# Long convolutions: taps of two tiles alternate on VectorE, layer-norm sums in column tiles, statistics per token

## The diff under test

Tiles 0, 1, 2 and 15 are still worked alone; tiles 3 to 14 go in pairs, whose taps alternate on VectorE, one accumulator for each tile, so that one add joins a tile. The ring `up` has four rows. The joins, the gated products and the z products are placed elsewhere in the lists. The sums over channels are made for two tiles at a time: four products of a 32-column stationary matrix (one column of ones), each into its own 32 partitions of one bank. The sums are then copied, transposed so that tokens are on the partitions, and the statistics computed on a few columns; minus the mean and 1/std are spread again by a diagonal matrix times ones. Centring and scaling take two tiles in one instruction. Cut to its core:

```diff
-        up = scratch[:, 0:3 * UPW].rearrange("p (r w) -> p r w", w=UPW)
+        up = scratch[:, 0:4 * UPW].rearrange("p (r w) -> p r w", w=UPW)
-                if c % 4 == 3:
-                    z_group(c // 4)
+                if c in (4, 8, 12, KE - 1):
+                    z_group((c - 1) // 4)
-        Z_BESIDE = {6: 5, 10: 6, 13: 7}
+        Z_BESIDE = {6: 5, 11: 6, 15: 7}
+        TILE_GROUPS = [(0,), (1,), (2,)] + [(c, c + 1) for c in range(3, KE - 1, 2)] + [(KE - 1,)]
+        SIGMOIDS = {0: (1,), 1: (2,), 2: (3, 4)} | {c: (c + 2,) for c in range(3, KE - 2)}
+        SQUARES = {3: (0,), 4: (1, 2)} | {c: (c - 2,) for c in range(5, KE)}
+        SUMS = {8: (0,)} | {2 * q + 7: (q,) for q in range(1, 5)}
+        one_column = cst[:, C_E1 + 15:C_E1 + 47]
...
# ScalarE, behind the last square
-            conf_z(act, n, 4)
+            nc.scalar.activation(l_warm, eps, ACT.Sqrt)
+            act.wait_ge(sqm_done, (j + 1) * (KE // 2))
+            nc.scalar.copy(x_sums, bank[7][:, 0:S]).then_inc(mean_done, 1)
             act.wait_ge(var_done, j + 1)
-            nc.scalar.activation(std[:, 0:S], std[:, 0:S], ACT.Sqrt, bias=eps).then_inc(lstd_done, 1)
+            nc.scalar.activation(l_var, l_var, ACT.Sqrt, bias=eps).then_inc(lstd_done, 1)
...
# VectorE: join of a pair, one add a tile
+                    if len(cs) == 2:
+                        nc.vector.tensor_tensor(yb[:, c, :], acc[gi % 2][:, a, :], accp[:, c % 2, 0, :], ALU.add).then_inc(done, 1)
+                        continue
...
# VectorE: the taps
+            for gi, cs in enumerate(TILE_GROUPS):
...
+                for i in range(TAPS_DVE * len(cs)):
+                    a = i % 2
+                    k, c = (i // 2, cs[a]) if pair else (i, cs[0])
+                    if pair and i == 8:
+                        join(gi - 1)
...
+                    if pair and i == 13 and cs[0] + 2 < KE:
+                        gated(cs[0] + 2)
+                    if pair and i == 32 and cs[0] + 3 < KE:
+                        gated(cs[0] + 3)
...
+                    if c == KE - 1 and i == 6:
+                        join(gi - 1)
...
# VectorE: statistics on a few columns, then two tiles in one instruction
+            dve.wait_ge(stat_tr, j + 1)
+            chain(dve, nc.vector.tensor_reduce(l_sums, sums, AX, ALU.add))
+            chain(dve, nc.vector.tensor_scalar(l_negm, l_sums[:, :, 0], -1.0 / E, None, ALU.mult))
+            chain(dve, nc.vector.tensor_tensor(l_msq, l_negm, l_negm, ALU.mult))
+            nc.vector.scalar_tensor_tensor(l_var, l_sums[:, :, 1], 1.0 / E, l_msq, ALU.mult, ALU.subtract).then_inc(var_done, 1)
+            diagonal(0, l_negm)
+            dve.wait_ge(lstd_done, j + 1)
+            chain(dve, nc.vector.reciprocal(l_rstd, l_var))
+            diagonal(1, l_rstd)
...
+            def centre(q):
+                nc.vector.tensor_tensor(yb[:, 2 * q:2 * q + 2, :], yb[:, 2 * q:2 * q + 2, :], both(3), ALU.add).then_inc(dc_done, 1)
...
# TensorE
-            def sum_of(c):
...
-                mm = nc.tensor.matmul(bank[7][:, 0:S], ones, yb[:, c, :], start=(c == 0), stop=(c == KE - 1))
...
-            def squares_of(c):
...
-                nc.tensor.matmul(bank[6][:, 0:S], ones, sq4[:, c % 4, :], start=(c == 0), stop=(c == KE - 1)).then_inc(sqm_done, 1)
+            def pair_sums(q):
+                pe.wait_ge(conv_done, j * KE + 2 * q + 2)
+                pe.wait_ge(sqd_done, j * KE + 2 * q + 2)
+                srcs = [yb[:, 2 * q, :], yb[:, 2 * q + 1, :], csq[:, 2 * q % 3, :], csq[:, (2 * q + 1) % 3, :]]
+                for i, src in enumerate(srcs):
+                    mm = nc.tensor.matmul(bank[7][32 * i:32 * i + 32, 0:S], one_column, src, start=(q == 0), stop=(q == KE // 2 - 1))
+                mm.then_inc(sqm_done, 1)
+            def stats_turned():
+                pe.wait_ge(mean_done, j + 1)
+                nc.tensor.transpose(bank[6][:, 0:P], x_sums[:, 0:P], ident)
+                nc.tensor.transpose(bank[6][:, P:S], x_sums[:, P:S], ident).then_inc(stat_tr, 1)
+            def spread(i):
+                pe.wait_ge(stat_diag, 4 * j + 2 * i + 2)
+                nc.tensor.matmul(bank[3 - i][:, 0:S], ones, l_diag[i], start=True, stop=True).then_inc(stat_spread, 1)
...
+            proj_T(pe, *n["z"][4])
+            for q in (5, 6, 7):
+                pair_sums(q)
+            proj_T(pe, *n["z"][5], at_k={1: stats_turned, 3: lambda: spread(0), 6: lambda: spread(1)})
+            for i in range(6, 8):
+                proj_T(pe, *n["z"][i])
```

More of the change, by code:

```diff
@@ L177, in program @@
         UPW = TAPS - 1 + S
-        up = scratch[:, 0:3 * UPW].rearrange("p (r w) -> p r w", w=UPW)
-        tmp = scratch[:, 900:900 + 4 * S].rearrange("p (r w) -> p r w", w=S)
-        accp = scratch[:, 1924:1924 + 4 * S].rearrange("p (r a w) -> p r a w", a=2, w=S)
+        up = scratch[:, 0:4 * UPW].rearrange("p (r w) -> p r w", w=UPW)
+        tmp = scratch[:, 1144:1144 + 4 * S].rearrange("p (r w) -> p r w", w=S)
+        accp = scratch[:, 2168:2168 + 4 * S].rearrange("p (r a w) -> p r a w", a=2, w=S)
+        csg = scratch[:, 3192:3192 + 2 * S].rearrange("p (r w) -> p r w", w=S)
+        csq = scratch[:, 3704:3704 + 3 * S].rearrange("p (r w) -> p r w", w=S)
         sg = scratch[:, 2948:2948 + 2 * S].rearrange("p (r w) -> p r w", w=S)
@@ L188, in program @@
         shift = bank[3][:, 0:S]
-        negm, rstd = bank[3][:, 0:S], bank[2][:, 0:S]
         skew = nc.dram_tensor("skew", (HEADS2, COPIES, TABLE), F32, kind="Internal").ap()
@@ L726, in products, with proj_T @@
             return mm
-        def proj_T(pe, g, u, first=False, ph=0, at=None):
+        def proj_T(pe, g, u, first=False, ph=0, at=None, at_k=None):
             b = at if at is not None else take_bank(pe, g)
@@ L744, in proj_T @@
                         mm = nc.tensor.matmul(o, halves[h][1][:, k, :], sqb[:, k, :], start=(k == 0), stop=(k == KD - 1))
+                        if at_k and a == 0 and k in at_k:
+                            at_k[k]()
                         continue
@@ L887, in program @@
             n_["y0"] = y0
-        Z_BESIDE = {6: 5, 10: 6, 13: 7}
+        Z_BESIDE = {6: 5, 11: 6, 15: 7}
         AHEAD_BESIDE = {8: 6, 13: 7}
         OUT_BESIDE = {13: 0, 15: 1}
+        TILE_GROUPS = [(0,), (1,), (2,)] + [(c, c + 1) for c in range(3, KE - 1, 2)] + [(KE - 1,)]
[3 more added lines that the diff above has]
+        one_column = cst[:, C_E1 + 15:C_E1 + 47]
+        x_sums = rr[:, 0:S]
+        l_sums = small[:, 208:212].rearrange("p (b s) -> p b s", b=TB)
+        l_negm, l_msq, l_var, l_rstd = (small[:, 212 + 2 * i:214 + 2 * i] for i in range(4))
+        l_warm = small[:, 220:221]
+        l_diag = [tmp[:, 2 * i:2 * i + 2, :].rearrange("p r w -> p (r w)")[:, 0:S] for i in range(2)]
+        stat_tr, stat_diag, stat_spread = sem("stat_tr"), sem("stat_diag"), sem("stat_spread")
         def z_bank(n, i):
@@ L911, in sigmoid @@
             def sigmoid(c):
-                if c % 4 == 0 and c:
-                    conf_z(act, n, c // 4 - 1)
+                if c in (6, 10, 14):
+                    conf_z(act, n, (c - 6) // 4)
                 g, u = n["vg"][c]
@@ L921, in sigmoid @@
                     act.wait_ge(u_done, j * KE + c - 1)
-                nc.scalar.activation(sg[:, c % 2, :], bank[g % 2][:, S:2 * S], ACT.Sigmoid).then_inc(sg_done, 1)
+                nc.scalar.activation(csg[:, c % 2, :], bank[g % 2][:, S:2 * S], ACT.Sigmoid).then_inc(sg_done, 1)
                 if j == 0 and c == 1:
@@ L931, in square @@
                 act.wait_ge(conv_done, j * KE + c + 1)
-                wait(act, sqm_done, j * KE + c - 3)
-                nc.scalar.activation(sq4[:, c % 4, :], yb[:, c, :], ACT.Square).then_inc(sqd_done, 1)
+                wait(act, sqm_done, j * (KE // 2) + (c - 3) // 2 + 1 if c >= 3 else 0)
+                nc.scalar.activation(csq[:, c % 3, :], yb[:, c, :], ACT.Square).then_inc(sqd_done, 1)
             sigmoid(0)
@@ L939, in conf_act @@
                     if i == TAPS_POOL // 3:
-                        if c + 1 < KE:
-                            sigmoid(c + 1)
-                        else:
+                        for s in SIGMOIDS.get(c, ())[0:1]:
+                            sigmoid(s)
+                        if c == KE - 2:
                             conf_z(act, n, 3)
-                    if i == 2 * TAPS_POOL // 3 and c >= 3:
-                        square(c - 3)
+                        if c == KE - 1:
+                            conf_z(act, n, 4)
+                    if i == 2 * TAPS_POOL // 3:
+                        for s in SIGMOIDS.get(c, ())[1:]:
+                            sigmoid(s)
+                        for s in SQUARES.get(c, ()):
+                            square(s)
                     k = TAPS_DVE + i
@@ L948, in conf_act @@
                     wait(act, tap_done, m - 3)
-                    src = up[:, c % 3, k:k + S]
+                    src = up[:, c % 4, k:k + S]
```

(153 more changed lines are left out.)

## The computation

```python
def layer_norm(x, g, b):
    mu = jnp.mean(x, axis=-1, keepdims=True)
    var = jnp.mean(jnp.square(x - mu), axis=-1, keepdims=True)
    return (x - mu) * lax.rsqrt(var + 1e-6) * g + b

def conformer_conv_mixer(h, w_in, conv_w, conv_b, ln_g, ln_b, w_out):
    val, glu_gate, z = jnp.split(h @ w_in, 3, axis=-1)
    u = val * jax.nn.sigmoid(glu_gate)
    u = causal_depthwise_conv(u, conv_w) + conv_b      # 31 taps, per channel
    u = jax.nn.silu(layer_norm(u, ln_g, ln_b))         # over 2048 channels
    return (u * jax.nn.silu(z)) @ w_out
```

## Where the time went without the edit

| | before |
|---|---|
| median of 3 runs | 1542.19 us |
| profiled execution: own time, span | 1541.97 us, 1540.2 us |
| PE busy | 1510.3 us (98%) |
| PE weight load busy | 1399.5 us (91%) |
| DVE busy | 1039.6 us (68%) |
| ACT busy | 828.4 us (54%) |
| POOL busy | 502.5 us (33%) |
| mean granted TensorE clock | 0.996 |
| chain that ended last | PE 78%, DVE 13%, ACT 4%, issue 2% |

### Its profile

One profiled execution on the slowest core, in us unless ns is written; L12 is line 12 of the kernel. 1 busy time (PEld: TensorE's weight loads), 2 busy tenths in 40 slices (PEclk: granted clock), 3 DMA queues, 4 the chain that ended last, 5 costly groups with the idle time before them and its releaser, 6 DMA issues.

```text
span 1540.2 us, 27235 instructions
## 1 busy us (share of the span) xinstructions
PE 1510.3 (98%) x10457; PEld 1399.5 (91%) x10457; DVE 1039.6 (68%) x2144; ACT 828.4 (54%) x1525; POOL 502.5 (33%) x464
## 2 busy tenths in 40 slices
PE   7999999999999999999999999999999999999998
PEld 6888899998899999999988889989887778999998
DVE  4899966555777786666699998655154557775522
ACT  3766666545665544444466666454255556554442
POOL 0777642433333200000077765165221112000043
PEclk9999999999999999999999999999999999999999
DMA  6464365666654568765444445555641123576563
GB/s 196 137 155 137 120 200 163 218 176 152 130 157 141 165 192 210 192 188 192 137 137 138 139 135 172 168 166 162 175 155 56 56 83 117 169 208 182 159 175 115
DMA packets 325013, 239.54 MB, mean 156 GB/s; under 512 B 18017, under 2 KB 309235, under 8 KB 324884
## 3 DMA queue, kind: packets, MB, share of 16 engines
q1 hardware_dynamic: 312808, 228.70, 51.4%
q10 hardware_dynamic: 12076, 9.09, 2.6%
HBM read 236.02 MB, written 1.75 MB: 154 GB/s over the span
## 4 chain that ended last, share of the span: by engine, by line
PE 78%; DVE 13%; ACT 4%; issue 2%; DMA 1%; POOL 1%; DVEq 0%; SPq 0%; ACTq 0%; POOLq 0%
PE bank L744 16%; PE bank L746 7%; PE bank L747 7%; PE bank L748 7%; PE bank L795 3%; DVE bank L1069 3%; PE bank L797 3%; PE bank L796 3%; PE bank L1545 3%; PE bank L1547 3%; PE bank L1546 3%; DVE wlo L380 2%; PE bank L1199 2%; PE bank L758 2%; PE bank L1308 2%
## 5 line engine op out<-in xcount | busy, mean ns | idle before, releaser
L380 POOL TENSOR_TENSOR wlo<-ring,whi 128x1024 fp32r<-128x1024 f32 (+1 forms) x106 | 255.2, 2414 | 871.1 <-ACT whi L371 871.1
L371 ACT CAST whi<-ring 128x1024 fp32r<-128x1024 f32 (+1 forms) x340 | 341.0, 1020 | 230.2 <-PE bank L748 78.6
L380 DVE TENSOR_TENSOR wlo<-ring,whi 128x1024 fp32r<-128x1024 f32 (+2 forms) x234 | 292.5, 1259 | 182.1 <-ACT whi L371 180.7
L744 PE MATMUL bank<-sqb,ring 128*128 128x256 f32 x1504 | 332.0, 381 | 2.3 <-DVE sqb L646 2.3
L744 PEld LDWEIGHTS bank<-sqb,ring 128*128 128x128 f32 x1504 | 286.5, 191 | 42.9 <-issue 2.5
L746 PE MATMUL bank<-xh,whi 128*128 128x256 f32 x928 | 264.7, 285 | 2.7 <-DVE xl L668 2.7
L747 PE MATMUL bank<-xl,whi 128*128 128x256 f32 x928 | 263.5, 284 | 0.0
L748 PE MATMUL bank<-xh,wlo 128*128 128x256 f32 x928 | 263.4, 284 | 0.0
L1006 POOL TENSOR_TENSOR scratch<-scratch 128x256 f32<-128x256 f32 x288 | 200.1, 732 | 114.1 <-ACT scratch L951 103.3
L1069 DVE SCALAR_TENSOR_TENSOR bank<-scratch,convw,bank 128x256 f32<-128x256 f32 x576 | 231.1, 482 | 0.0
L746 PEld LDWEIGHTS bank<-xh,whi 128*128 128x128 f32 x928 | 179.0, 193 | 5.8 <-issue 2.9
(11 more groups left out here) (299 smaller groups left out, 2875.4 us busy)
## 6 DMA issues: line engine op xcount, KB each, us to landing
ring<-in_a_w_in_dram SPq DMA_DIRECT2D x64, 512.0 KB, 5.2
ring<-in_b_w_in_dram SPq DMA_DIRECT2D x32, 1024.0 KB, 6.0
ring<-in_c_w_in_dram SPq DMA_DIRECT2D x64, 512.0 KB, 5.3
ring<-in_w_in_dram SPq DMA_DIRECT2D x26, 1024.0 KB, 5.4
ring<-in_w_ffn_in_dram SPq DMA_DIRECT2D x44, 512.0 KB, 5.2
ring<-in_a_w_in_dram SPq DMA_DIRECT2D x16, 1024.0 KB, 5.1
ring<-in_a_w_out_dram SPq DMA_DIRECT2D x16, 1024.0 KB, 5.8
ring<-in_w_ffn_out_dram SPq DMA_DIRECT2D x16, 704.0 KB, 4.5
```

Of the source, the lines that this page charges most:

```text
L371: nc.scalar.copy(piece(whi, h)[:, :, 0:n], src).then_inc(hi_done, 1)
L380: engine.tensor_tensor(piece(wlo, h)[:, :, 0:n], src, piece(whi, h)[:, :, 0:n].bitcast(F32), ALU.subtract).then_inc(done, 1)
L744: mm = nc.tensor.matmul(o, halves[h][1][:, k, :], sqb[:, k, :], start=(k == 0), stop=(k == KD - 1))
```

## Timing with the edit

Run time went up by 1.4%.

| | before | after |
|---|---|---|
| median | 1542.15 us (4 runs) | 1563.13 us (4 runs, 1559.4 to 1566.01) |
| ratio | | 1.0136, 95% interval 1.011 to 1.0163 |
| profiled execution: own time, span | 1541.97 us, 1540.2 us | 1561.13 us, 1559.3 us |
| PE, DVE busy | 1510.3 us, 1039.6 us | 1498.6 us, 1018.4 us |
| mean granted TensorE clock | 0.996 | 0.986 |

The kernel is 21 us slower, although PE is busy 12 us less and DVE 21 us less. Two rows of the page after show where to look: the slices in tenths of busy time, and the chain that ended last, in which DVE now has 18% instead of 13%.

What follows compares the result with a forecast made beforehand. TensorE and VectorE run level in the convolutions, with VectorE setting the stage afterwards. About -4 us, 2 us of transposes and spreads, 0.7 and 1 us of waiting were netted to -3 us a layer, -6 in two: 1536 us, range 1528 to 1544.

Steps and rivals of the forecast that it cites:

- so the stage is set by DVE afterwards: about -4 us until the last join: Convolution layers: with TensorE relieved more, VectorE sets the pace and its last join comes about 4 us earlier.
- the 1.5 us at the last tile: Last tile of a convolution: GpSimd's sum may start only some 2 us later, so 1.5 us of saving is given back.
- The four 32-column products of a pair run side by side, eight groups cost about 4 us: Column sums of a layer: narrow products overlap on TensorE, about 4 us instead of about 15 us for 32 full products.
- The strongest way to the other side: Column sums: narrow products do not overlap, no PE time is saved, about 1546 us; slower in general had chance 0.13.
- PE: -9 us a layer: TensorE's work per convolution layer: cheaper column sums, less about 2 us for two transposes and two spreading products, save 9 us.
- VectorE: -5.4 us a layer: VectorE's taps in a convolution layer: tiles 3 to 14 each lose one joining add of 0.45 us, 5.4 us less.
- PE idle for about 5 us there: TensorE, up to the last join of a convolution layer: it waits about 5 us for VectorE.
- Behind it PE carries 2 us ... and perhaps 0.7 us waiting: Behind the last join: transposes and spreads add 2 us on TensorE, waiting for the statistics between them perhaps 0.7 us.
- Net about -3 us a layer: Sum claimed for one convolution layer with its statistics and output products: about 3 us saved, 6 us in two layers.
- Pairs in the final normalisation shorten what is already hidden: Final normalisation: working tiles by pairs only shortens work hidden behind z products, 20.88 us of which follow the sums.
- about 1 us of waiting comes back: First output products of a layer: about 1 us of waiting comes back.

## Review

### Why the prediction was wrong

The forecast was 1536 us, 6 us faster, in a range of 1528 to 1544; the kernel took 1563.13 us against 1542.15. The step that failed is "so the stage is set by DVE afterwards: about -4 us until the last join": instructions saved on VectorE were booked as time saved, with no new wait beside the 1.5 us at the last tile. The last column sums came 5.1 us later in each layer instead.

**The main cause.** The work per layer did shrink on both engines, but the new order of the lists made engines that work strictly in order wait for each other, at three places. Each was undone alone, and all three undone together bring the kernel to 1543.97 us, within 0.2% of before:

- Pairing the taps: with the taps worked tile by tile again, in the order of squares and sums that goes with it, and the new statistics kept, the kernel took 1553.13 us, 10.0 us less. A pair cannot begin until two tiles are there, and the next two are asked for while it runs. VectorE waited 13.9 us in the second convolution for sigmoids and GpSimd's sums, 0.4 us without pairs, which more than eats the saved adds.
- The order behind the statistics: the low parts of two tiles (what is left of a float32 value when its rounded high part is taken off) came behind the weight splits of both. With the old order put back alone it took 1555.92 us, 7.2 us less; the first output product went from 58.2 to 50.9 us.
- The clock: TensorE, ahead of VectorE, stood still for 8.61 and 4.63 us before the last sums, and the granted clock was 0.54 from 176 to 190 us, mostly the lower of the two levels, 1.2 GHz. With 25 unused products a layer put into these stops, and nothing else changed, the kernel took 1558.66 us, 4.5 us less; 2.5 us of that show in the z products right behind the stops, the rest is not shown to be the clock's.

**"The four 32-column products of a pair run side by side, eight groups cost about 4 us": right.** The records of a group of four begin within 0.25 us, and the next full product follows 0.57 us behind the first (118.75 to 119.32 us), so eight groups cost 4.6 us against 13.8 for 32 full products (about 15 in the forecast). The last two groups ran at the lower clock and took 1.0 us each. The Trainium skill, in "TensorE: Matmul & The Clock Gate", section "Packing small matmuls", states that products whose outputs lie in different 32-partition slices run concurrently, and gives 2.38 times for three. The trace agrees with the first, and has about 3 times for four (a full product of this kind steps on by 0.43 us, four of them by 1.7). The strongest way to the other side that the forecast named, no overlap and 1546 us, did not happen; the kernel was slower by another road.

**"PE: -9 us a layer": nearly right, and worth nothing.** At the full clock the column sums cost 9.2 us less a layer, and the two transposes and two spreading products cost 1.2 us where 2 were forecast, so about -8 us. As part of it ran at the lower clock, PE's busy time fell by 12 us in both layers together. But PE had finished all but the last sums at 170 us and then stood still until 184.35, but for one group of sums at 178.64. Time taken off an engine counts up to where the next engine ends, and that one had become later: the last column sums came 5.1 us later in both layers, not 4 us earlier.

**"VectorE: -5.4 us a layer": right as work, wrong as time.** VectorE's busy time fell by 5.6 us in the first convolution and 6.0 in the second. With the pairs, 12.8 to 14.2 us of waits stood against it in the second layer. Two tries to place them away failed: with the gated products at taps 26 and 38 instead of 13 and 32 (and the first sum one tile earlier) the sum of VectorE's waits was 12.9 us, with the first z products one or two tiles later as well as the first sum earlier 14.2 us, and the stage took 157.2 and 158.9 us against 158.3. Which of the hand-overs between TensorE, ScalarE, GpSimd and VectorE binds first was not isolated; shown is only that the waits belong to the pairs and survive each shift that was tried. The 1.5 us given back for GpSimd's last sum was near: the wait was 1.36 us.

**"PE idle for about 5 us there": 13.2 us.** And the forecast counted idle time of TensorE as free. It was not: the first four records of the next product took 2.08 us instead of 1.13, and the sums and transposes on the path took longer with them. The Trainium skill, in "TensorE: Matmul & The Clock Gate", section "What's actually happening", states that the throttled clock of 1.2 GHz is the default and that activity of the engine releases it to 2.4 GHz. The trace agrees: 0.54 behind the wait, 1.00 where the wait was filled.

**"Behind it PE carries 2 us ... and perhaps 0.7 us waiting": 3.4 us.** The z stage grew from 20.7 to 24.1 us: 1.2 us was clock (22.9 us with the wait filled), some 1.2 us the two transposes and two spreading products (1.4 us at the clock they had: 187.23 to 187.66, 189.13 to 189.65, 190.94 to 191.38 us). The other 1.0 us was not taken apart; with the stops filled, a wait of 0.38 us for the statistics is part of it.

**"Net about -3 us a layer": the terms do not give it.** -4 until the last join, +2 for transposes and spreads and +0.7 of waiting make -1.3 us, and the 1 us at the output products makes -2.3 if it is time won back and -0.3 if it is added. In two layers that is 1538 to 1542 us and not 1536. This is a slip beside the main miss, as these terms forecast no loss either.

**"Pairs in the final normalisation shorten what is already hidden" and "about 1 us of waiting comes back": wrong.** This was the second step that failed. VectorE's own time there was indeed hidden, but its list also carries weight splits and low parts that ScalarE, GpSimd and TensorE wait for. Rounding the low parts to pairs put tile 11 behind a split whose weights were still on their way; GpSimd waited 7.56 us, then split its weights, and TensorE waited 2.85 and 2.52 us. In the kernel before, TensorE's wait there was 0.75 us.

### What to carry to other kernels

When two engines run level, an edit that makes one of them take its inputs in larger units is a change of every hand-over around it: count what each list waits for at each new place, not only the instructions saved. When operations are fused by pairs, keep what stands between them (splits for other engines, releases of small buffers) at its old grain; the fused operation may be off the path while the order of its neighbours is on it. If an engine gets ahead and must stop in front of a short critical piece, look at its clock behind the stop; work that nobody needs can be cheaper than idling.

### What the runs showed of the hardware

- Four float32 products of 32 columns into four slices of one bank cost 0.57 us together, where one full product steps on by 0.43 us.
- A stop of 8.61 us left TensorE at the lower clock through a group of sums, a second stop and the first part of the next product (0.54 granted over 14 us). In the kernel with single taps a stop of 2.17 us left the next sums at full length (0.41 us), and one of 4.71 us right behind it was followed by sums of 0.64 us.
- With 25 products added to each layer, none of whose results is read, the kernel took 1558.66 us instead of 1563.13. The z products behind them took 2.5 us less in the two layers.
- A single stop of 2.81 us, for a weight split in the first output product, was followed by the lower clock in the same kernel (0.83 granted from 215 to 225 us). With the low parts in their old order that product had no stop, and the granted clock was 1.00 in this stretch.
- VectorE's small operations on two to eight columns took 0.16 to 0.17 us each, against 0.42 us for 256 columns; the reciprocal fell from 1.75 us on 256 columns to 0.17 us on 2. That gain was eaten by transposes, spreading products and their hand-overs: from the start of the last joining add to the first scaled tile it took 7.4 us in the first layer of the kernel before, 8.9 us in the kernel after, and 7.5 us with the 25 extra products in front.
